# Head norms of the shared projection: Sqrt and a VectorE reciprocal in place of Ln and Exp, and two heads finished later

**Profile.** One profiled execution on the slowest core, in us unless ns is written; L12 is line 12 of the kernel. 1 busy time (PEld: TensorE's weight loads), 2 busy tenths in 40 slices (PEclk: granted clock), 3 DMA queues, 4 the chain that ended last, 5 costly groups with the idle time before them and its releaser, 6 DMA issues. The chain is left out here.

```text
span 2898.1 us, 56480 instructions
## 1 busy us (share of the span) xinstructions
PE 2751.1 (95%) x22965; PEld 2234.3 (77%) x22965; DVE 1762.4 (61%) x2360; ACT 1249.2 (43%) x2220; POOL 1432.6 (49%) x1154
## 2 busy tenths in 40 slices
PE   7999989999889999999999799999999999999998
PEld 5888777777767788888787677767778788887787
DVE  6333466556452755655997854547744755666995
ACT  3111344333232433334443788967643433334442
POOL 6344134344352554555655655566542555555653
PEclk9999999989989999999999899999999999999999
DMA  5333100000032143335652232353221243335641
GB/s 197 110 109 108 58 27 25 25 25 25 4 118 101 58 131 116 111 99 168 193 156 74 66 103 95 97 180 122 77 102 66 80 131 116 117 103 184 192 136 69
DMA packets 290600, 295.35 MB, mean 102 GB/s; under 512 B 11623, under 2 KB 223709, under 8 KB 289193
## 3 DMA queue, kind: packets, MB, share of 16 engines
q1 hardware_dynamic: 286808, 283.74, 31.1%
q10 hardware_dynamic: 3056, 7.97, 0.8%
q0 software_dynamic: 480, 0.03, 0.0%
HBM read 200.30 MB, written 88.65 MB: 100 GB/s over the span
## 5 line engine op out<-in xcount | busy, mean ns | idle before, releaser
L312 POOL TENSOR_TENSOR w_lo_b<-w_raw_b,w_hi_b 128x512 fp32r<-128x512 f32 (+3 forms) x540 | 762.7, 1415 | 651.0 <-ACT w_hi_b L346 647.5
L413 PE MATMUL ps<-b_freed,w_hi_b 128*128 128x512 f32 x1540 | 532.6, 392 | 10.4 <-DVE b_freed L1371 7.5
L346 ACT ACTIVATE w_hi_b<-w_raw_b 128x512 fp32r<-128x512 f32 (+3 forms) x498 | 295.0, 596 | 443.4 <-PE ps L3486 204.6
L413 PE MATMUL ps<-b_first,w_hi_b 128*128 128x512 f32 x1100 | 356.6, 389 | 1.2 <-issue 1.2
L413 PEld LDWEIGHTS ps<-b_freed,w_hi_b 128*128 128x128 f32 x1540 | 289.9, 189 | 76.0 <-DVE b_freed L1371 7.6
L413 PE MATMUL ps<-b_first,w_lo_b 128*128 128x512 f32 x660 | 256.9, 389 | 0.0
L413 PEld LDWEIGHTS ps<-b_first,w_hi_b 128*128 128x128 f32 x1100 | 206.4, 188 | 44.5 <-issue 1.6
L2108 POOL TENSOR_TENSOR join<-lab,consts_sb 128x256 f32<-128x256 f32 x120 | 99.9, 834 | 284.1 <-DVE lab L2268 152.9
L3486 PE MATMUL ps<-b_freed,w_hi_b 128*128 128x512 f32 x616 | 215.9, 397 | 13.8 <-DVE x_res L3293 13.6
L3067 ACT ACTIVATE x_res<-ps 128x512 f32<-128x512 f32 (+1 forms) x172 | 103.9, 604 | 197.8 <-PE ps L413 197.8
L413 PE MATMUL ps<-b_kept,w_hi_b 128*128 128x512 f32 x440 | 177.8, 404 | 5.3 <-ACT x_res L3067 5.3
(11 more groups left out here) (493 smaller groups left out, 6648.7 us busy)
## 6 DMA issues: line engine op xcount, KB each, us to landing
w_raw_b<-in_w_gate_up SPq DMA_DIRECT2D x88, 512.0 KB, 4.4
act_dram<-x_res SPq DMA_DIRECT2D x42, 512.0 KB, 6.1
sum_dram<-x_res SPq DMA_DIRECT2D x40, 512.0 KB, 2.9
w_raw_b<-in_w_down SPq DMA_DIRECT2D x28, 512.0 KB, 6.4
stage<-sum_dram SPq DMA_DIRECT2D x54, 256.0 KB, 3.6
stage<-act_dram SPq DMA_DIRECT2D x50, 256.0 KB, 4.6
w_raw_a<-in_a_w_in SPq DMA_DIRECT2D x23, 512.0 KB, 4.7
u_dram<-evac_a SPq DMA_DIRECT2D x16, 512.0 KB, 3.0
```

The lines of the kernel that those rows point to most:

```text
L312: nc.gpsimd.tensor_tensor(self.wlo[:, r, 0:n, :], source, self.whi[:, r, 0:n, :].bitcast(F32), ALU.subtract).then_inc(self.w_lo, 1)
L346: self.nc.scalar.activation(self.whi[:, j % RING, 0:unit.sizes[b], :], self.block_source(j), ACT.Copy).then_inc(self.w_cast, 1)
L413: mm = self.nc.tensor.matmul(self.ps[:, bank, :], w[:, r, k, :], self.part(lo, block)[:, k, :], start=(start and k == 0 and a == 0 and lo ...
```

**Timings so far.**

| | before |
|---|---|
| median of 3 executions | 2893.71 us (2889.62 to 2899.86) |
| profiled execution, its own time | 2899.86 us |
| its span in the trace | 2898.1 us |
| PE busy (TensorE matmul) | 2751.1 us, 95% |
| DVE busy (VectorE) | 1762.4 us, 61% |
| ACT busy (ScalarE) | 1249.2 us, 43% |
| POOL busy (GpSimd) | 1432.6 us, 49% |

**Task.**

```python
def rms_norm(x, g, eps=RMS_EPS):
    xf = x.astype(jnp.float32)
    y = xf * lax.rsqrt(jnp.mean(xf * xf, axis=-1, keepdims=True) + eps)
    return (y * g.astype(jnp.float32)).astype(x.dtype)
...
def shared_kv(h, kv_norm_g, w_kv, b_f, k_gain):
    kvf = rms_norm(h, kv_norm_g) @ w_kv
    k = rms_norm(split_heads(kvf[..., :D_MAIN], N_MAIN_HEADS), k_gain)
    v = split_heads(kvf[..., D_MAIN:2 * D_MAIN], N_MAIN_HEADS)
...
        u = rms_norm(x, mix_norm[l]) @ b_w_in[j]
        q = rms_norm(split_heads(u[..., :D_MAIN], N_MAIN_HEADS), b_q_gain[j])
        o = forgetting_attention(q, k_sh, v_sh, c_sh).reshape(bsz, t, D_MAIN)
        main = o * jax.nn.sigmoid(u[..., D_MAIN:2 * D_MAIN])
```

**Patch.**

`root_head` takes Sqrt in one activation in place of Ln and then Exp with scale -0.5. `finish_head` gets a VectorE reciprocal of the same 128x1024 tile ahead of its multiply. In the pairs for which `late(p)` holds, 9 and 12 (the pair two before has two heads), the sum of squares, the root and the finish of the head stand later in the lists of TensorE, ScalarE and VectorE. The semaphore between Ln and Exp goes, and one between reciprocal and multiply comes.

```diff
--- before.py
+++ after.py
@@ -1134,6 +1134,7 @@
         heads = [(p, i) for p in range(1, N + 1) for i in range(2) if pairs[p][i][0] in ("keys", "head")]
         heads_of = lambda p: [j for j, (q, _) in enumerate(heads) if q == p]
         values = [p for p in range(1, N + 1) if pairs[p][1][0] == "vt"]
+        late = lambda p: p > 2 and len(heads_of(p - 2)) == 2
         gates = [(p, i) for p in range(1, N + 1) for i in range(2) if pairs[p][i][0] == "gate"]
         late_slots = FINISHED[1:]
         kept_flat = (self.mem_k[:].rearrange("p a b -> p (a b)"), self.mem_v[:].rearrange("p a b c -> p (a b c)"))
@@ -1147,11 +1148,10 @@
             rms_spread, rms_kept = sg("rms_spread"), sg("rms_kept")
             f_in, f_part, f_out = sg("f_in"), sg("f_part"), sg("f_out")
             snapped, summed, scaled = sg("snapped"), sg("summed"), sg("scaled")
-            head_sq, head_sums, head_root, head_out = (sg("head_" + n) for n in ("sq", "sums", "root", "out"))
+            head_sq, head_sums, head_root, head_rn, head_out = (sg("head_" + n) for n in ("sq", "sums", "root", "rn", "out"))
             v_turned, v_out, gate_out = sg("v_turned"), sg("v_out"), sg("gate_out")
             stored = [[sg(f"stored{r}_{i}") for i in range(2)] for r in range(2)]
             f_stored = sg("f_stored")
-            head_log = sg("head_log")
             block = ctx.enter_context(nc.Block())
 
             @block.sync
@@ -1249,9 +1249,7 @@
 
                 def root_head(j):
                     act.wait_ge(head_sums, j + 1)
-                    nc.scalar.activation(head_work(j), ps[:, 6:8, :], ACT.Ln, scale=1.0 / HD, bias=self.const("rms_eps")).then_inc(head_log, 1)
-                    act.wait_ge(head_log, j + 1)
-                    nc.scalar.activation(head_work(j), head_work(j), ACT.Exp, scale=-0.5).then_inc(head_root, 1)
+                    nc.scalar.activation(head_work(j), ps[:, 6:8, :], ACT.Sqrt, scale=1.0 / HD, bias=self.const("rms_eps")).then_inc(head_root, 1)
 
                 def open_gate(p, i):
                     act.wait_ge(scaled, scale_no(p, i))
@@ -1312,7 +1310,7 @@
                             act.wait_ge(stored[p % 2][0], 16 * ((p - 1) // 2))
                         snap(p, 0, 0, b)
                     ahead(0)
-                    if before:
+                    if before and not late(p):
                         root_head(before[0])
                     if len(before) == 2:
                         square_head(before[1])
@@ -1326,6 +1324,8 @@
                         act.wait_ge(self.block_done, j + 3)
                         snap(p, 0, 1, b)
                     ahead(2)
+                    if late(p):
+                        root_head(before[0])
                     gain_part(1)
                     if p > 1:
                         act.wait_ge(self.block_done, j + 4)
@@ -1385,6 +1385,8 @@
                 def finish_head(j):
                     p, i = heads[j]
                     dve.wait_ge(head_root, j + 1)
+                    nc.vector.reciprocal(head_work(j), head_work(j)).then_inc(head_rn, 1)
+                    dve.wait_ge(head_rn, j + 1)
                     nc.vector.scalar_tensor_tensor(out=out(p, i), in0=out(p, i), scalar=head_gain(*pairs[p][i]), in1=head_work(j),
                                                    op0=ALU.mult, op1=ALU.mult).then_inc(head_out, 1)
 
@@ -1424,13 +1426,15 @@
                         scale(p - 1, 1)
                     if p < N:
                         self.early_sums(dve, u0 + p + 1)
-                    if before:
+                    if before and not late(p):
                         finish_head(before[0])
                     dve.wait_ge(self.block_done, j + 2)
                     dve.wait_ge(snapped, 4 * p - 3)
                     tt(out(p, 0)[:, 0, :], out(p, 0)[:, 0, :], ps[:, b + 2, :], ALU.add).then_inc(summed, 1)
                     if 1 < p < N:
                         self.late_sums(dve, u0 + p + 1)
+                    if late(p):
+                        finish_head(before[0])
                     dve.wait_ge(self.block_done, j + 5)
                     dve.wait_ge(snapped, 4 * p - 1)
                     tt(out(p, 1)[:, 1, :], out(p, 1)[:, 1, :], ps[:, b, :], ALU.add).then_inc(summed, 1)
@@ -1529,6 +1533,8 @@
                     pe.wait_ge(t_lo, 1)
                     pe.wait_ge(snapped, 4 * p - 3)
                     self.product(pe, j + 2, b, 2, False, False)
+                    if late(p):
+                        head_sum(before[0])
                     pe.wait_ge(t_lo, 2)
                     self.product(pe, j + 3, b + 1, 3, True, False)
                     if p == 1:
```

**Predicted.** TensorE, full for 233.78 of 235 us, was taken as the bound, so only its waits count: about 2 and 2.5 us, twice 4.5 making 9 us at most, put at +7 for unseen slack: 2901 us, 2894 to 2908.

**Effect.** The edit cost 0.69% of the run time.

| | before | changed |
|---|---|---|
| median of 7 executions | 2889.62 us (2883.82 to 2899.86) | 2907.89 us (2904.72 to 2925.87) |
| span of the profiled execution | 2898.1 us | 2914.6 us |
| DVE busy | 1762.4 us | 1847.8 us |
| ACT busy | 1249.2 us | 1208.4 us |

The ratio of changed to before is 1.0069, with a 95% interval of 1.0048 to 1.0091: the change is slower by 14 to 26 us, the centre being 20 us. The forecast was 2901 us.

What follows compares the result with a forecast made beforehand.

Steps and rivals of the forecast that it cites:

- fewer table loads and no Exp would gain nothing: On ScalarE, two 1.28 us table loads per head become one or none and the Exp goes; alone this gains nothing.
- the price of a reciprocal: On VectorE, one reciprocal of 128x1024 takes 6.55 us, so fourteen add 91.8 us.
- pairs with one head have room: Root about 2.3 us sooner, sums behind it about 4.2 us later; this still fits before the seventh product.
- About 0.6 us to spare: In pairs with one head, the slack claimed ahead of the seventh product, give or take.
- 218 of 235 us: VectorE's work in this stretch with the reciprocals, 126.3 us without them: room on average, but not everywhere.
- the two spots where TensorE would wait: Behind pairs 8 and 11: about 2 us for a late copy, about 2.5 us more before the last product.
- 9 us at most: Upper bound on the added time: TensorE's waits of 4.5 us, taken twice.
- The clock: TensorE's granted clock where the change acts, read as 1.00 before; no loss of clock was counted.
- The late root of pair 9: Head finished after the late sums; worked through for pair 12: reciprocal ends near 1897, costing about 2.5 us.
- The discount: Slack that couldn't be seen should take some of the 9 us, so the sum was put at +7 us.

**Why the prediction had the waits in place and missed their cost.**

Forecast were 7 us more, measured 14 to 26, with 20 as the centre. The main cause of the outcome is the VectorE reciprocal of 128x1024, 6.55 us each, where it stands in the way of TensorE: two in one pair (8 and 11), and one at the late place, in series with root, multiply and sum ahead of the seventh product (pairs 9 and 12). Without the reciprocals the changed kernel took 0.9995 of the time before (0.9977 to 1.0013), and the stretch of the projection from VectorE's last sum of pair 1 to that of pair 13 took 260.6 us as before (260.9); with them it took 278.8 us and the kernel 1.0069 of the time.

**Right: fewer table loads and no Exp would gain nothing.** TensorE was full in this stage (233.78 of 235 us at clock 1.00). ScalarE's busy time fell by 40.8 us, the table loads at the roots from 27 to 5, and the kernel without reciprocals was no faster. The Trainium skill, page "ScalarE: Activation LUTs", section "Table sets: the hidden batching unit", has Ln then Exp as one table load. Here the 14 Ln had 13 loads and the 14 Exp 14, each of 1.28 us; the measurement decides.

**Right: the price of a reciprocal.** It was read from a row of the same shape elsewhere in the kernel, 6.55 us, and was 6.55 us. A multiply over the same tile took 1.28 us. The Trainium skill, page "VectorE: DVE Perf Modes", section "First, the fixed hardware budget", describes the reciprocal as an iterative divide with a repeat count of 8; the measured 5.1 times of a multiply go that way.

**Right: pairs with one head have room.** With at most one reciprocal a pair, all at the early place, pairs 3 to 13 took 213.7 us against 213.8 before. About 0.6 us to spare was the reading; in pairs 8 and 11 of the changed kernel VectorE waited 0.85 and 0.65 us ahead of the sum in question. An average wouldn't have told: of 273 us in the changed kernel VectorE was busy for 218.7, and still too late for TensorE in pairs 9 and 12, twice in each. The prediction's 218 of 235 us was a little high: it put all fourteen reciprocals into a window that ends at 1900 us, behind which the last head is rooted (1903.1), so thirteen belong there, some 211 us; nothing in the sum hangs on it. Pair 2 is the exception. In the kernel before VectorE's work in it began only 11.6 us ahead of the sum that the seventh product needs (16.3 us in pair 8), and in the changed kernel TensorE waited 1.20 us there; pairs 1 to 3 took 48.8 in place of 47.05 us. Why they took between 48.8 and 50.8 us in the variants with reciprocals stays open.

**Right in place: the two spots where TensorE would wait.** The prediction had about 2 us ahead of the third product of pairs 9 and 12, for a copy that stands behind square and scaling, and about 2.5 us ahead of the seventh. The waits were 2.17 and 2.17 us, and 3.51 and 2.65 us.

**Wrong: the sum, "9 us at most", then cut to 7.** It was made of TensorE's waits alone. From pair 3 on the loss was 16.2 us. Three things were mis-sized.

1. The clock. I took TensorE's granted clock as 1.00 throughout, as it was before. Behind three of the four waits it stood at 0.60 to 0.66 over windows of 2.5 to 4.5 us, a mean of full speed and half of it. Window length times the missing share gives 4.50 x 0.34 + 2.50 x 0.40 + 3.30 x 0.35 = 3.7 us, and about 1.5 us more in the windows behind those (3.00 x 0.06 + 3.00 x 0.24 + 8.00 x 0.07): an estimate of 5.2 us of TensorE's time. Not all of it was a cost. With TensorE's waits filled with matmuls that nobody needs the clock stayed at 1.00 and pairs 3 to 13 took 226.8 in place of 230.0 us, 3.2 us less. The first 1.7 us of the estimate (4.50 x 0.34 and 3.00 x 0.06), behind the wait ahead of the third product of pair 9, cost nothing: from that product to the seventh it was 18.00 us with the lower clock and 18.00 us without, as the seventh waits for VectorE. The 3.2 us came in behind the seventh products of pairs 9 and 12, 1.6 us each. With the heads of pairs 9 and 12 at the early place the filling made 222.6 of 225.6 us. The Trainium skill, page "TensorE: Matmul & The Clock Gate", section "What's actually happening", has two levels only, 1.2 and 2.4 GHz; the windows of 0.50 and 1.00 agree.
2. The late root of pair 9. The prediction let its reciprocal start as soon as VectorE was free. VectorE was free at 1825.6 and waited 2.62 us. At the late place the root stands behind a scaling of weights for which ScalarE waited 4.44 us, until the load was there; the load had been asked for 3.4 us later than before (1820.88 in place of 1817.49 us), ScalarE having stood still for 6.95 us. The load wasn't all of it: the head sum itself ended only at 1825.86, its four matmuls taking 2.24 us at the lower clock and 1.88 us in pair 12, and the root takes 1.1 us. The wait was 3.51 in place of 2.5 us.
3. The discount. 9 us were cut to 7 for slack that couldn't be seen. There was none; what hadn't been seen were costs. The waits by themselves were 2.17 + 3.51 + 2.17 + 2.65 = 10.5 us, already over the bound. As an account of TensorE's time these and the 5.2 us of the clock make 15.7 of the 16.2 us.

**Not seen: the late placement is a cause of its own.** The prediction treated it as given. With the heads of pairs 9 and 12 at the early place the stretch was 4.1 us shorter (274.7 us). With the second reciprocal of pairs 8 and 11 taken out instead, these heads keeping Ln and Exp, it was 4.7 us shorter (274.1 us), though this edit adds a table load of 1.28 us ahead of each late root. With both it was 14.3 us shorter (264.5 us), and from pair 3 on as short as before. Whoever had tried one of them would have taken it for a small effect, since the other keeps TensorE waiting: at the late place root (1.1 us), reciprocal (6.55), multiply (1.3) and sum (0.7), 9.65 us in series, start behind the head sum and must be done before the seventh product, with three products of 2.72 us, 8.2 us, between; at the early place, behind a second reciprocal, the square comes 3.35 us too late for the head sum.

**What to carry to other kernels.**

When an operation is moved to an engine with a low average load, walk through its list period by period and find the one with two such operations; and count from the moment the operand is there, on the engine that makes it, with what that engine waits for. A wait of TensorE can cost more than its length: behind one of 3.35 us it ran 5.7 us at half clock, 2.85 us less work done, so a bound made of waits alone can be too low. What the clock takes is a cost only where TensorE doesn't wait again soon after: with the waits filled the stage was about 3 us shorter, where the windows had 4.3 and 5.2 us. Two causes that cover each other have to be taken away together before either is judged.

**What the runs showed of the hardware that was not expected.**

- TensorE's granted clock fell behind waits of 2.17, 3.51 and 2.65 us, to 0.66, 0.60 and 0.65 of full speed in the windows behind them, and didn't fall behind another wait of 2.17 us (1.00). Which waits are followed by a lower clock can't be told from these traces by their length.
- Idle matmuls during a wait kept the clock at 1.00 and shortened the stage by 3 us, in two kernels.
- With TensorE at half its clock, four head-sum matmuls took 3.37 to 3.78 in place of 1.9 us.
